# The second layer's closing stages over 544 columns, in halves of 272, in place of 560

### Which function is being tuned?

```python
D_MODEL, SEQ, N_META, DEC_BATCH, DEC_SEQ, D_FF = 1024, 512, 16, 8, 4, 2816
def swiglu(x, wg, wu, wd):
    return (jax.nn.silu(x @ wg) * (x @ wu)) @ wd

def trunk(h, ...):
    for layer in range(2):
        xn = rmsnorm(h, norm_g[layer, 0])
        mix = mixer(xn, ...)     # ends with: concat(heads) @ w_out
        h = h + rmsnorm(mix, norm_g[layer, 1])
        ff = swiglu(rmsnorm(h, norm_g[layer, 2]), ffn_wg[layer], ffn_wu[layer], ffn_wd[layer])
        h = h + rmsnorm(ff, norm_g[layer, 3])
# y_prompt is h of the prompt without its first 16 positions; y_sample is h of the samples
```

### What does the change do?

For the second layer `T0` is 16 and `HF`, the width of a half, is 272; for the first layer they are 0 and 280, as before. The halves of the second layer are columns 16 to 288 and 288 to 560. Every matmul of `close_layer` up to the last norm, every eviction, square, norm step, SiLU and split of activations runs over these columns alone. The number of instructions, the weights, their splitting, the waits and the closing transposes (six blocks of columns from 0 to 560) are as before. The start columns of the buffers in SBUF are not changed; those whose rows are one half wide have rows of 272.

```diff
@@ close_layer @@
+        T0 = META if last_layer else 0
+        HF = (T - T0) // 2
+        HALVES = [slice(T0, T0 + HF), slice(T0 + HF, T)]
+        LIVE = slice(T0, T)
...
-        hid_h = [at("hidden_high_a", 0, [128, FC, HALF], F32R), at("hidden_high_b", 26912, [128, FC, HALF], F32R)]
+        hid_h = [at("hidden_high_a", 0, [128, FC, HF], F32R), at("hidden_high_b", 26912, [128, FC, HF], F32R)]
...
-        HALVES = [slice(0, HALF), slice(HALF, T)]
...
                 def both(tl, wh, wl, xh, xl, first, last):
                     for w, m, s in ((wh, xh, 0), (wh, xl, 1), (wl, xh, 2)):
                         for a in range(2):
-                            done = mm(banks[2 * tl + a][:, 0:HALF], w, m[a], start=first and s == 0, stop=last and s == 2)
+                            done = mm(banks[2 * tl + a][:, 0:HF], w, m[a], start=first and s == 0, stop=last and s == 2)
...
-                        pe.wait_ge(h_done, 16 + KC * (t0 + n > HALF) + kk + 4)
+                        pe.wait_ge(h_done, 16 + KC * (t0 + n > T0 + HF) + kk + 4)
...
-                    nc.scalar.copy(x_h[:, k, :], mixed[:, k, :]).then_inc(mix_h, 1)
+                    nc.scalar.copy(x_h[:, k, LIVE], mixed[:, k, LIVE]).then_inc(mix_h, 1)
...
-                    nc.scalar.activation(silu[:, slot, :], silu[:, slot, :], ACT.Silu).then_inc(silu_act[slot], 1)
+                    nc.scalar.activation(silu[:, slot, LIVE], silu[:, slot, LIVE], ACT.Silu).then_inc(silu_act[slot], 1)
...
-                        g.tensor_tensor(silu[:, slot, :], silu[:, slot, :], rstd[:, :], ALU.mult)
+                        g.tensor_tensor(silu[:, slot, LIVE], silu[:, slot, LIVE], rstd[:, LIVE], ALU.mult)
```

More of the change, by code:

```diff
@@ L1849, in close_layer @@
         o = at("projected_out", 0, [128, KC, T])
-        hid_h = [at("hidden_high_a", 0, [128, FC, HALF], F32R), at("hidden_high_b", 26912, [128, FC, HALF], F32R)]
-        hid_l = [at("hidden_low_a", 20752, [128, FC, HALF], F32R), at("hidden_low_b", 33072, [128, FC, HALF], F32R)]
+        hid_h = [at("hidden_high_a", 0, [128, FC, HF], F32R), at("hidden_high_b", 26912, [128, FC, HF], F32R)]
+        hid_l = [at("hidden_low_a", 20752, [128, FC, HF], F32R), at("hidden_low_b", 33072, [128, FC, HF], F32R)]
         w_h, w_l = at("w_high", 6160, [128, 2, 1408], F32R), at("w_low", 8976, [128, 2, 1408], F32R)
@@ L1860, in close_layer @@
         acc, acc_h = at("square_sum", 34192, [128, T]), at("h_square_sum", 4480, [128, T])
-        n_h, n_l = at("normed_high_a", 11792, [128, KC, HALF], F32R), at("normed_low_a", 14032, [128, KC, HALF], F32R)
-        n_b = at("normed_b", 16272, [128, KC, 2, HALF], F32R)
+        n_h, n_l = at("normed_high_a", 11792, [128, KC, HF], F32R), at("normed_low_a", 14032, [128, KC, HF], F32R)
+        n_b = at("normed_b", 16272, [128, KC, 2, HF], F32R)
         acc_o, sq_o = at("ffn_square_sum", 39232, [128, T]), at("ffn_squares", 39792, [128, T])
         g_h, g_l = at("next_w_high", 0, [128, 4, 1024], F32R), at("next_w_low", 20752, [128, 4, 1024], F32R)
-        sq_n = [at("next_squares", col, [128, HALF]) for col in (*range(4096, 6056, HALF), 24848)]
+        sq_n = [at("next_squares", col, [128, HF]) for col in (*range(4096, 6056, HF), 24848)]
         acc_n = at("next_square_sum", 25128, [128, T])
         yt = at("tokens_out", 0, [128, 6, D])
-        HALVES = [slice(0, HALF), slice(HALF, T)]
         UP_END, DOWN_END = 26, 34
@@ L1971, in both @@
                         for a in range(2):
-                            done = mm(banks[2 * tl + a][:, 0:HALF], w, m[a], start=first and s == 0, stop=last and s == 2)
+                            done = mm(banks[2 * tl + a][:, 0:HF], w, m[a], start=first and s == 0, stop=last and s == 2)
                     return done
                 def one(bank, wh, wl, xh, xl, first, last):
-                    mm(bank[:, 0:HALF], wh, xh, start=first, stop=False)
-                    mm(bank[:, 0:HALF], wh, xl, start=False, stop=False)
-                    return mm(bank[:, 0:HALF], wl, xh, start=False, stop=last)
+                    mm(bank[:, 0:HF], wh, xh, start=first, stop=False)
+                    mm(bank[:, 0:HF], wh, xl, start=False, stop=False)
+                    return mm(bank[:, 0:HF], wl, xh, start=False, stop=last)
                 def x_of(t, k):
@@ L2009, in _ @@
                 pe.wait_ge(o_acc, 5)
-                mm(banks[1][:, 0:HALF], ones[:, :], acc[:, HALVES[0]], start=True, stop=False)
+                mm(banks[1][:, 0:HF], ones[:, :], acc[:, HALVES[0]], start=True, stop=False)
                 pe.wait_ge(o_sq, 13)
-                mm(banks[1][:, 0:HALF], ones[:, :], sq[6][:, HALVES[0]], start=False, stop=False)
+                mm(banks[1][:, 0:HF], ones[:, :], sq[6][:, HALVES[0]], start=False, stop=False)
                 half_tile(6, 1).then_inc(used[0], 1)
                 pe.wait_ge(o_sq, 14)
-                mm(banks[1][:, 0:HALF], ones[:, :], sq[7][:, HALVES[0]], start=False, stop=True).then_inc(o_sum, 1)
+                mm(banks[1][:, 0:HF], ones[:, :], sq[7][:, HALVES[0]], start=False, stop=True).then_inc(o_sum, 1)
                 half_tile(7, 1).then_inc(used[1], 1)
@@ L2021, in first_products @@
                     for t in tiles:
-                        bank = banks[2 * t + a][:, 0:HALF]
+                        bank = banks[2 * t + a][:, 0:HF]
                         if k == 0 and a == 0:
@@ L2028, in first_products @@
                     for t in tiles:
-                        last = mm(banks[2 * t + a][:, 0:HALF], fw[t][0][:, k], xl, start=False, stop=(k == KC - 1))
+                        last = mm(banks[2 * t + a][:, 0:HF], fw[t][0][:, k], xl, start=False, stop=(k == KC - 1))
                         if a and k == KC - 1:
@@ L2040, in first_tiles @@
                             for i, src in enumerate(parts):
-                                last = mm(banks[3][:, 0:HALF], ones[:, :], src[:, HALVES[1]], start=(i == 0),
+                                last = mm(banks[3][:, 0:HF], ones[:, :], src[:, HALVES[1]], start=(i == 0),
                                           stop=(i == len(parts) - 1))
@@ L2048, in first_tiles @@
                             pe.wait_ge(o_evac_b, 2 + nn)
-                            mm(banks[7][:, 0:HALF], ones[:, :], hsum[:, HALVES[0]], start=True, stop=True).then_inc(h_sum, 1)
+                            mm(banks[7][:, 0:HF], ones[:, :], hsum[:, HALVES[0]], start=True, stop=True).then_inc(h_sum, 1)
                     pe.wait_ge(h_acc, 14 * nn + 2 * KC - 2)
                     pe.wait_ge(h_root, 2 * nn + 1)
-                    mm(banks[7][:, 0:HALF], ones[:, :], hsum[:, HALVES[1]], start=True, stop=True).then_inc(h_sum, 1)
+                    mm(banks[7][:, 0:HF], ones[:, :], hsum[:, HALVES[1]], start=True, stop=True).then_inc(h_sum, 1)
                     pe.wait_ge(h_root, 2 * nn + 2)
@@ L2106, in sum_first_half @@
                     pe.wait_ge(f_acc, 6)
-                    mm(banks[1][:, 0:HALF], ones[:, :], acc_o[:, HALVES[0]], start=True, stop=False)
+                    mm(banks[1][:, 0:HF], ones[:, :], acc_o[:, HALVES[0]], start=True, stop=False)
                     pe.wait_ge(f_sq, 8)
-                    mm(banks[1][:, 0:HALF], ones[:, :], sq_o[:, HALVES[0]], start=False, stop=True).then_inc(o_sum, 1)
+                    mm(banks[1][:, 0:HF], ones[:, :], sq_o[:, HALVES[0]], start=False, stop=True).then_inc(o_sum, 1)
                 down_piece(7, 1, 0, (1,), sum_first_half).then_inc(used[0], 1)
@@ L2115, in _ @@
                     for i, src in enumerate((acc_o, sq_o)):
-                        last = mm(banks[3][:, 0:HALF], ones[:, :], src[:, HALVES[1]], start=(i == 0), stop=(i == 1))
+                        last = mm(banks[3][:, 0:HF], ones[:, :], src[:, HALVES[1]], start=(i == 0), stop=(i == 1))
                     last.then_inc(o_sum, 1)
@@ L2203, in _ @@
                 act.wait_ge(o_sum, 1)
-                nc.scalar.activation(rpost[:, HALVES[0]], banks[1][:, 0:HALF], ACT.Sqrt, bias=eps[:, 0:1],
+                nc.scalar.activation(rpost[:, HALVES[0]], banks[1][:, 0:HF], ACT.Sqrt, bias=eps[:, 0:1],
                                      scale=1.0 / D).then_inc(o_root, 1)
@@ L2208, in _ @@
                     bank = banks[2 * (n - 4) + 1]
-                    square(n, 1, bank[:, 0:HALF])
-                    nc.scalar.copy(o[:, n, HALVES[1]], bank[:, 0:HALF]).then_inc(o_evac_b, 1)
+                    square(n, 1, bank[:, 0:HF])
+                    nc.scalar.copy(o[:, n, HALVES[1]], bank[:, 0:HF]).then_inc(o_evac_b, 1)
                 def o_root_of(nn, a):
                     act.wait_ge(o_sum, 2 * nn + a + 1)
-                    nc.scalar.activation(rpost[:, HALVES[a]], banks[2 * a + 1][:, 0:HALF], ACT.Sqrt, bias=eps[:, 0:1],
+                    nc.scalar.activation(rpost[:, HALVES[a]], banks[2 * a + 1][:, 0:HF], ACT.Sqrt, bias=eps[:, 0:1],
                                          scale=1.0 / D).then_inc(o_root, 1)
@@ L2218, in h_root_of @@
```

(30 more changed lines are left out.)

### What did one profiled run look like?

The page is one execution under the profiler, slowest core; times in us unless marked ns, Lnnn a source line. Parts: engine busy times, 40 slices in busy tenths (PEclk is TensorE's granted clock), DMA queues, the critical chain, the costliest instruction groups (busy, mean ns, idle before and its releaser), DMA issues. The chain is left out here.

```text
span 1746.9 us, 30782 instructions
## 1 busy us (share of the span) xinstructions
PE 1626.4 (93%) x12261; PEld 1510.0 (86%) x12261; DVE 818.1 (47%) x1489; ACT 483.9 (28%) x747; POOL 293.6 (17%) x370
## 2 busy tenths in 40 slices
PE   8999999988899999999998899996599999999996
PEld 6999965766498999999998899873498999999996
DVE  5333543544457434443223877237557344443225
ACT  3111322435245222222112322224234222222111
POOL 2411001300000433333002000000302333432000
PEclk8999988989999999999999999987699999999998
DMA  4323061777440232324232222301220323233211
GB/s 137 91 83 85 24 177 43 222 225 225 138 122 25 73 96 72 96 74 122 68 98 85 64 79 81 116 11 55 74 73 25 96 72 96 75 102 100 82 51 52
DMA packets 225844, 160.91 MB, mean 92 GB/s; under 512 B 17949, under 2 KB 206089, under 8 KB 225760
## 3 DMA queue, kind: packets, MB, share of 16 engines
q1 hardware_dynamic: 222480, 157.94, 31.1%
q0 software_dynamic: 3280, 1.85, 0.5%
HBM read 150.13 MB, written 9.89 MB: 92 GB/s over the span
## 5 line engine op out<-in xcount | busy, mean ns | idle before, releaser
L2171 ACT CAST w_high<-ring 128x1024 fp32r<-128x1024 f32 (+1 forms) x148 | 165.6, 1119 | 739.6 <-PE psum L1972 715.7
L1972 PE MATMUL psum<-mixed_high,w_high 128*128 128x280 f32 x1472 | 310.3, 292 | 15.0 <-DVE mixed_low L2368 13.0
L1972 PE MATMUL psum<-mixed_high,w_low 128*128 128x280 f32 x1472 | 312.3, 293 | 0.0
L1972 PE MATMUL psum<-mixed_low,w_high 128*128 128x280 f32 x1472 | 309.3, 292 | 0.0
L2360 DVE TENSOR_TENSOR w_low<-ring,w_high 128x1024 fp32r<-128x1024 f32 (+1 forms) x148 | 237.1, 1602 | 136.2 <-ACT w_high L2171 136.2
L1972 PEld LDWEIGHTS psum<-mixed_high,w_high 128*128 128x128 f32 x1472 | 235.7, 189 | 16.1 <-DVE w_low L2360 13.7
L1972 PEld LDWEIGHTS psum<-mixed_high,w_low 128*128 128x128 f32 x1472 | 236.2, 190 | 0.0
L1972 PEld LDWEIGHTS psum<-mixed_low,w_high 128*128 128x128 f32 x1472 | 233.6, 189 | 0.0
L2576 POOL TENSOR_TENSOR silu<-silu,rstd 128x560 f32<-128x560 f32 x44 | 61.4, 1395 | 603.2 <-DVE silu L2440 603.2
L2440 DVE TENSOR_TENSOR silu<-silu,psum 128x280 f32<-128x280 f32 x88 | 35.3, 443 | 156.1 <-PE psum L1972 154.5
L343 PE MATMUL psum<-normed_high,w_low 128*128 128x280 f32 x448 | 94.6, 292 | 0.0
(11 more groups left out here) (489 smaller groups left out, 3182.1 us busy)
## 6 DMA issues: line engine op xcount, KB each, us to landing
ring<-in_ffn_wd SPq DMA_DIRECT2D x16, 1408.0 KB, 7.0
ring<-in_ffn_wg SPq DMA_DIRECT2D x40, 512.0 KB, 4.0
ring<-in_ffn_wu SPq DMA_DIRECT2D x40, 512.0 KB, 5.2
ring<-in_w_in_even SPq DMA_DIRECT2D x14, 1024.0 KB, 5.4
ring<-in_w_in_odd SPq DMA_DIRECT2D x12, 1024.0 KB, 5.2
ring<-in_cache_fox_k SPq DMA_DIRECT2D x44, 256.0 KB, 4.2
projected<-in_cache_fox_v SPq DMA_DIRECT2D x28, 256.0 KB, 2.9
projected<-in_cache_fox_k SPq DMA_DIRECT2D x20, 256.0 KB, 3.6
```

Source lines behind the costliest of these rows:

```text
L1972: done = mm(banks[2 * tl + a][:, 0:HALF], w, m[a], start=first and s == 0, stop=last and s == 2)
L2171: nc.scalar.copy(dst, src).then_inc(w_hi[p], 1)
```

### What were the times without the change?

| | us |
|---|---|
| Median of three runs | 1754.94 |
| Lowest and highest run | 1749.29 and 1761.32 |
| Span of the profiled execution | 1746.9 |
| TensorE busy in it | 1626.4 (93%) |
| VectorE busy | 818.1 (47%) |
| ScalarE busy | 483.9 (28%) |
| GpSimd busy | 293.6 (17%) |
| Mean granted TensorE clock | 0.955 |

### What happened to the run time?

Change in run time: -0.48%.

The changed kernel took 1744.5 us (median of 20 runs, 1736.0 to 1752.0), beside 1750.7 us for 20 runs of the kernel before. The two medians are 6.2 us apart. The ratio on record, which is estimated over all these runs and not from the medians, is 0.9952, 95% interval 0.9937 to 0.9967: 8.4 us less, between 5.8 and 11.0. It is the gain that the text goes by. The profiled execution's span is 1737.8 us, where it was 1746.9.

What follows compares the result with a forecast made beforehand. TensorE's gapless matmul stream was taken to bound the dense projections. 11.8 us from 3552 narrower matmuls plus under 1 us from the norms made 12 to 13 us, giving 1743 us, 8 times in 10 between 1735 and 1755.

Steps and rivals of the forecast that it cites:

- The main cause: Second layer's gate, up and down projections: TensorE's gapless matmul stream sets the time; 3552 narrower matmuls save 11.8 us.
- columns at 2.4 GHz plus 11 ns: Each 128 ns matmul step: 117 ns for 280 columns plus 11 ns fixed; 8 columns fewer save 3.3 ns.
- Other engines' narrower work is worth nothing in the dense stretches: Gate, up and down projections: VectorE, ScalarE and GpSimd are busy under half the time, so narrowing them gains nothing.
- The rival, that the weight load sets the step: Matmul stream: 128 by 128 loads set the 128 ns, only norms gain, 1754 us; the column reading got 0.7.
- The slower way: Piece boundaries: quicker TensorE waits for split weights, 0.3 us at some 56 pieces, adding 17 us, ending at 1760.
- the term for the norms: Norms on the chain: reciprocal of 1.90 us and 0.42 us steps lose up to 3%, saving under 1 us.

### Why was the prediction right in its way, and somewhat high in the gain?

The prediction was 1743 us, 12 to 13 us less than before. The change brought 8.4 us (5.8 to 11.0) over 20 runs and 10.2 us (5.6 to 14.7) in a second set of 9, with the medians at 1744.5 and 1741.6 us. That the first lies within 2 us of 1743 is partly luck: the gain was put some 4 us too high, and the three runs of the kernel before from which it was taken had a median of 1754.9 us, where 20 runs have 1750.7. The range, 1735 to 1755 us, would also have held the 1754 of a rival by which the matmuls gain nothing.

**The main cause was named rightly and is shown.** The second layer's closing stages are set by TensorE's unbroken stream of matmuls, and a matmul's step in it shrinks with its columns. In the gate and up projection a matmul started every 128.6 ns with 280 columns, every 125.3 with 272, and every 118.6 with 256, which is 0.42 ns for each column, that is its time at 2.4 GHz, beside some 12 ns that stay. The gate, up and down projections, 2844 matmuls, went from 367.2 to 357.0 us in the traces, and the output projection up to the first root from 50.5 to 49.4. With the matmuls alone narrowed, and the work of all other engines left as wide as before, the kernel was 8.8 us faster (4.6 to 13.0).

**A step as "columns at 2.4 GHz plus 11 ns" had the right slope and a slightly wrong rest.** The 128 ns came from dividing 50 us by a count that also holds the two or three matmuls already running; by their starts the step was 128.6 ns and the rest 12. The gain of 3.3 ns for 8 columns doesn't depend on it, and was met in the gate and up projection. But the rest is not the same everywhere: in the down projection it was 12.3 ns at 280 columns, 11.4 at 272 and 10.5 at 256, so that the step fell faster there, for a reason that is open.

**"Other engines' narrower work is worth nothing in the dense stretches" was not quite settled.** With the matmuls alone narrowed the step was 126.0 ns, and with the whole change 125.3 (125.7 and 124.7 in the down projection), 2.2 us over those loops. The whole change also starts the halves at other columns and has shorter hidden rows, and no run tells these apart.

**The rival, that the weight load sets the step, is false at 272 columns and true not far below.** The step would have stayed at its 128.6 ns. With halves of 160 columns it stood at 111.7 ns, where the columns are 67 ns. Matmuls of 4 columns with the same load of 128 by 128, in a part of the kernel that the change leaves alone, start 112 ns apart, so that the trace of the kernel before already had the stream at another width that the prediction missed, and it put the load's floor well below 128 ns. As an estimate from these numbers, (111.7 - 12) times 2.4, the floor is met below about 240 columns. By the Trainium skill, TensorE: Matmul & The Clock Gate, section LDWEIGHTS (loading the stationary operand), 128 columns of weights take about 107 ns; the 111.7 ns bear that out to 5 ns.

**The slower way didn't happen.** That was TensorE running into the split weights at the piece boundaries, at 0.3 us a piece. TensorE's waits in the dense loops are as before, one of 1.0 us; the split weights are ready in time.

**The step that failed is the term for the norms**, "under 1 us in all", taken as a pure gain. Each operation on VectorE did shrink (1.90 to 1.85 us, 0.42 to 0.41), and the last norm with the stores gained 0.4 us. But the middle norm went from 35.9 to 36.55 us, a loss of 0.7. In both traces of the whole change the granted clock fell there to between 0.74 and 0.92 in stretches of 5 us, and TensorE, which has slack in that norm at the full clock, came onto the chain. With the matmuls alone narrowed, where VectorE's operations keep their length, the norm took 37.3 us, so the fall is put at 1.4 us. It was in all five traces with 272 or 256 columns and in neither of the two before; putting the 192 matmuls under the norm back to 280 columns didn't take it away. What brings the fall is not shown. The sum also priced those 192 matmuls like the rest, 0.6 us, though TensorE has idle time there; with them alone back at 280 columns the norm took 37.4 us and not 37.3, so their width is worth 0.1.

**What is left of the shortfall lies outside the changed stage.** The stage itself is 11.2 us shorter in the first pair of traces (485.8 against 497.0), and 12.9 in the second (485.9 against 498.8). The time measured fell by less. In the traces the stage began at 1249.9 and 1251.3 us before and at 1252.0 and 1253.5 us after, behind code that is the same. Of that delay against the first trace before, 1.5 and 2.4 us arose between 128 and 150 us, where the mean granted clock from 130 to 145 us was 0.89 and 0.77 in the two traces of the change, and 1.00 in the first trace before. The second trace before had 0.77 there and lost 2.4 us too. So this fall also comes without the change, and with so few traces its spread can be chance. The fastest runs of the two kernels are 11.0 us apart in the first set and 10.7 in the second, close to the 11.2 of the stage, while the medians are 6.2 and 11.5 apart.

### What carries over to other kernels?

Where a stream of matmuls had no gap at a granted clock of 1.00, narrowing paid by the column, 0.42 ns each in the gate and up projection, as long as the step stayed above the 112 ns of a weight load of 128 by 128. Before counting on it, look through the whole trace for matmuls of another width with the same load, and take the step from start to start, as the count of a stretch holds those already running. A few per cent off many matmuls is worth little when the fixed part and the load are most of what is left: 16 dead columns in 560 gave half a per cent here. And look at the granted clock of the starved stages next to the stream, as they gave back a tenth of the gain here.

### What did the runs show of the hardware that was not expected?

At half clock no fixed part was seen beside the columns. These are TensorE's lines in the changed kernel at the start of the stage, with a granted clock of 0.50 (start us, us from first start to last end, what; two matmuls a line):

```profile
1252.61 0.66 PE L1975 MATMUL psum<-mixed_low,w_high 128*128 128x272 f32 x2
1253.06 0.65 PE L1975 MATMUL psum<-mixed_high,w_low 128*128 128x272 f32 x2
1253.51 0.66 PE L1975 MATMUL psum<-mixed_high,w_high 128*128 128x272 f32 x2
```

Two matmuls take 0.45 us, so one takes 225 ns, and 272 columns at 1.2 GHz are 227. At 2.4 GHz they would be 113 ns and are 125.3. The Trainium skill, TensorE: Matmul & The Clock Gate, section Back-to-back issue gap, gives columns/1.2 at the low clock and columns/2.4 plus 2.5 ns at the high one for the isolated gap of a matmul, and says that in a stream of loads and matmuls both set the spacing. The trace agrees at the low clock, and at the high one this stream has 12 ns in place of the 2.5.

The floor of the weight load went with the clock: 111.7 ns at 1.00 and 213.5 at 0.50, both with 160 columns. At half clock the 160 columns alone would be 133 ns.

A busy stream can also fail to get the clock. In the one trace with 160 columns TensorE and its loads showed as busy without a gap through the output projection, from 1252 us on, and the clock stayed at 0.50 until 1340 us; with 256, 272 and 280 columns it was at 1.00 after some 6 us of the same stage. The output projection's matmuls then took about 214 ns each (61.7 us for 288). That ate most of what narrower halves would have given: 1735 us in place of the 1560 to 1665 expected. Why the clock stayed low was not tried.

The time of one kernel also follows the clock from run to run. Over the 20 runs of the changed kernel the fastest, 1736.0 us, had a mean granted clock of 0.954 and the slowest, 1752.0 us, one of 0.941. That spread of 16 us is larger than the effect measured, so the stages of the traces say more about the cause than the medians do.
